# Selecting sample keys four bits a round, keeping a row buffer across stages, and moving three groups of loads

### Which function is being tuned?

```python
def dsa_core(q, qi, wi, t_pos, kidx, gather_kv, rel_bias, n_keep):      # n_keep = 256
    rel = jax.nn.relu(jnp.einsum('bthd,bsd->bths', qi, kidx))
    score = jnp.einsum('bths,bth->bts', rel, wi) * (IDX_HEADS * IDX_DIM) ** -0.5
    score = jnp.where(s_pos[None, None, :] <= t_pos[None, :, None], score, NEG)
    _, idx = lax.top_k(score, n_keep)          # the sample rows: 8 rows of 1,025 scores
    ...                                        # softmax attention over the selected keys

def modulate(x, g, shift, scale):
    return rms_norm(x, g) * (1 + scale) + shift

# every sub-layer: x += gate(c) * f(modulate(x, g, shift(c), scale(c)))
# even mixer: out = concat(attention, short convolution) @ w_out
# shift, scale, gate = split(silu(c) @ w_ada + b_ada)
# then a grouped top-2 mixture of 16 experts
```

### Which lines change?

- The sample rows' selection works on 128 rows: each of the 8 score rows is copied to 16 partitions by a product with a 0/1 table. In each of eight rounds the 16 copies of a row count against 16 guesses that differ in four bits (three in the last round); a product with a second table adds up in each copy how many of the 16 had enough, and three small operations turn that number into the next guess. The tables are made by GpSimd in the preparation stage. `finish` works on 128 rows and reads the copies from PSUM. The index weights `wi` are loaded in the selection stage.
- `MixedRows` is made once for both stages; the prompt stage ends with the load of the eighth tile's rows.
- In `stage_modulate`, GpSimd issues the loads of w_out and the gate, ahead of its memsets; sample sums, copies and adds stand one tile later, and the sample tile's squares come after the copy of tile 7.
- In `stage_project`, the slot filling is issued after the first four ada units.

```diff
@@ stage_modulate
             def _(pool):
                 if sample is not None:
+                    sample.load(pool, G, layer)
                     sample.S.gpsimd(pool)
                 pool.memset(ss[:, :, :], 1.0).then_inc(ss_filled, 1)
...
             def _(act):
-                if sample is not None:
-                    sample.load(act, G, layer)
                 act.wait_ge(ss_filled, 1)
...
-                    if sample is not None and t in (4, 5):
-                        sample.S.copy_parts(act, t - 4, 512)
-                    if sample is not None and t == 6:
+                    if sample is not None and t in (5, 6):
+                        sample.S.copy_parts(act, t - 5, 512)
+                    if sample is not None and t == 7:
                         squares(3)
                         roots(3)
...
                     sample.S.prepare(dve, G, G["smp_feat"])
+                    one(6)
                     sample.add(dve, step, 0)
-                    one(6)
+                    one(7)
                     sample.add(dve, step, 1)
                     root_inputs(3)
-                    one(7)
                     inverse(3)
                     one(8)
...
+                    if sample is not None and t in (5, 6):
+                        sample.fold(pe, t - 5)
                     if sample is not None and t in (4, 5):
-                        sample.fold(pe, t - 4)
-                    if sample is not None and t in (3, 4):
-                        sample.sum(pe, t - 3)
+                        sample.sum(pe, t - 4)
@@ stage_project
-                filling = finite_slots(sp, G, slots_filled) if fill else 0
                 if later:
                     for u in range(ADA_RING):
                         A.load(sp, G, u)
+                filling = finite_slots(sp, G, slots_filled) if fill else 0
@@ stage_even_prompt
                 X.store(sp, TILES - 2)
-                sp.wait_ge(X.stored, 16 * (TILES - 1))
+                X.load(sp, TILES - 1)
@@ stage_even_sample, preparation
-                    X.load(sp, 0)
...
-                    X.store(sp, 0)
+                    X.store(sp, TILES - 1)
@@ the four-bit rounds
+class FourBits:
+    COPIES = P // NB
+    SHIFTS = (27, 23, 19, 15, 11, 7, 3, 0)
+    ROUNDS = len(SHIFTS)
...
+    def begin(self, dve, step, sem, base):
+        self.base = base
+        for r, shift in enumerate(self.SHIFTS):
+            low = self.COPIES - 1 if shift else 7
+            step(dve.tensor_scalar(self.own[:, r:r + 1], self.place[:, :], low, shift, ALU.bitwise_and,
+                                   ALU.logical_shift_left), sem)
+        step(dve.memset(self.base[:, :], 0), sem)
+        step(dve.tensor_tensor(self.guess[:, :], self.base[:, :], self.own[:, 0:1].bitcast(U32), ALU.bitwise_or), sem)
+
+    def advance(self, dve, step, sem, r, places):
+        shift = self.SHIFTS[r]
+        each = 1.0 if shift else 0.5
+        step(dve.tensor_scalar(self.step[:, :], places[:, :], each, -1.0, ALU.mult, ALU.add), sem)
+        step(dve.scalar_tensor_tensor(self.base[:, :], self.step[:, :], shift, self.base[:, :], ALU.logical_shift_left,
+                                      ALU.bitwise_or), sem)
+        if r + 1 < self.ROUNDS:
+            step(dve.tensor_tensor(self.guess[:, :], self.base[:, :], self.own[:, r + 1:r + 2].bitcast(U32), ALU.bitwise_or), sem)
@@ stage_even_sample, selection, VectorE
+                    dve.wait_ge(wi_loaded, 16)
+                    step(dve.tensor_scalar(wi[:, :], wi[:, :], (IDXH * HD) ** -0.5, None, ALU.mult), scored)
                     dve.wait_ge(rel_loaded, 16)
...
-                    top.begin(dve, step, picked, score[:, :], PAST + 1)
-                    for b in top.BITS:
-                        top.round(dve, step, picked, b, PAST + 1)
-                    top.finish(dve, step, picked, score[:, :], PAST + 1)
+                    dve.wait_ge(copies_made, 1)
+                    copies = s_ps[:, :, :].rearrange("p a n -> p (a n)")[:, 0:W]
+                    top.begin(dve, step, picked, copies, W)
+                    F.begin(dve, step, picked, top.guess[1])
+                    for r in range(F.ROUNDS):
+                        step(dve.tensor_scalar(top.flag[:, :], top.sign[:, :], F.guess[:, :].bitcast(F32), 0.0, ALU.is_ge,
+                                               ALU.add, accum_out=top.count[:, :]), picked)
+                        step(dve.tensor_scalar(F.enough[:, :], top.count[:, :], top.need[:, :], None, ALU.is_ge), enough_made)
+                        dve.wait_ge(places_summed, r + 1)
+                        F.advance(dve, step, picked, r, n_ps[r % 2])
+                    top.finish(dve, step, picked, copies, W)
@@ the same, TensorE
+                    pe.wait_ge(scored, 1 + IDXH)
+                    for i, (a, e) in enumerate(spans):
+                        last = pe.matmul(s_ps[:, i, 0:e - a], F.copy[:, :, :].rearrange("p b j -> p (b j)"), score[0:NB, a:e],
+                                         start=True, stop=True)
+                    last.then_inc(copies_made, 1)
+                    for r in range(F.ROUNDS):
+                        pe.wait_ge(enough_made, r + 1)
+                        pe.matmul(n_ps[r % 2][:, :], F.same[:, :, :].rearrange("p b j -> p (b j)"), F.enough[:, :],
+                                  start=True, stop=True).then_inc(places_summed, 1)
```

More of the change, by code:

```diff
@@ L660, in _ @@
                     router.fold_parts(pe, TILES, NB)
-        clear_signals(nc, sems + (router.sems if router is not None else []) + (sample.sems if sample is not None else []))
+        clear_signals(nc, sems + (router.sems if router is not None else []) + (sample.sems if sample is not None else []),
+                      sample.pool_loads if sample is not None else ())
 class SampleStrips:
@@ L949, with __init__ @@
     PARTS = D // WIDE
-    def __init__(self, nc, c, G, source, tiles):
+    def __init__(self, nc, c, G, source, tiles, ring=1):
         self.w = G["x"][:, 0:TILES, :]
@@ L954, in __init__, with row @@
         self.source, self.dst, self.tiles = source, G["x_mid"], tiles
-        self.rows = tile_of(nc, c, "mixed_rows", [P, D])
-        self.sems = signals(nc, c, "out_gate_loaded w_gated mixed_loaded mixed_ready mixed_stored")
-        self.gate_loaded, self.gated, self.loaded, self.ready, self.stored = self.sems
+        self.ring = ring
+        self.rows = [tile_of(nc, c, f"mixed_rows{i}", [P, D]) for i in range(ring)]
+        self.loaded = signals(nc, c, " ".join(f"mixed_loaded{i}" for i in range(ring)))
+        self.stored = signals(nc, c, " ".join(f"mixed_stored{i}" for i in range(ring)))
+        self.own = signals(nc, c, "out_gate_loaded w_gated mixed_ready")
+        self.gate_loaded, self.gated, self.ready = self.own
+        self.sems = self.own + self.loaded + self.stored
+    def row(self, i):
+        return self.rows[i % self.ring]
     def load_gate(self, sp, G, layer):
-        sp.dma_start(self.rows[:, :], G["mod"][0, layer, 2 * D:3 * D].partition_broadcast(P)).then_inc(self.gate_loaded, 16)
+        sp.dma_start(self.rows[0][:, :], G["mod"][0, layer, 2 * D:3 * D].partition_broadcast(P)).then_inc(self.gate_loaded, 16)
     def scale(self, pool, k):
@@ L964, in scale, with wait_stored @@
             pool.wait_ge(self.gate_loaded, 16)
-        pool.tensor_tensor(self.w[:, k, :], self.w[:, k, :], self.rows[:, :], ALU.mult).then_inc(self.gated, 1)
+        pool.tensor_tensor(self.w[:, k, :], self.w[:, k, :], self.rows[0][:, :], ALU.mult).then_inc(self.gated, 1)
     def load(self, sp, i):
         at = self.tiles[i] * P
-        if i:
-            sp.wait_ge(self.stored, 16 * i)
-        sp.dma_start(self.rows[:, :], self.source[at:at + P, :]).then_inc(self.loaded, 16)
+        if i >= self.ring:
+            self.wait_stored(sp, i - self.ring)
+        sp.dma_start(self.row(i)[:, :], self.source[at:at + P, :]).then_inc(self.loaded[i % self.ring], 16)
+    def wait_stored(self, eng, i):
+        eng.wait_ge(self.stored[i % self.ring], 16 * (i // self.ring + 1))
     def store(self, sp, i):
@@ L975, in store @@
         sp.wait_ge(self.ready, self.PARTS * (i + 1))
-        sp.dma_start(self.dst[at:at + P, :], self.rows[:, :]).then_inc(self.stored, 16)
+        sp.dma_start(self.dst[at:at + P, :], self.row(i)[:, :]).then_inc(self.stored[i % self.ring], 16)
     def sum(self, pe, ps, i, j):
         if j == 0:
-            pe.wait_ge(self.loaded, 16 * (i + 1))
+            pe.wait_ge(self.loaded[i % self.ring], 16 * (i // self.ring + 1))
         m, cols = self.tiles[i], slice(j * self.WIDE, (j + 1) * self.WIDE)
@@ L983, in sum @@
             pe.matmul(ps, self.featT[:, k, m * P:(m + 1) * P], self.w[:, k, cols], start=(k == 0), stop=False)
-        return pe.matmul(ps, self.ident[:, :], self.rows[:, cols], start=False, stop=True)
+        return pe.matmul(ps, self.ident[:, :], self.row(i)[:, cols], start=False, stop=True)
     def take(self, act, ps, i, j):
```

(105 more changed lines are left out.)

13 lines of the change are left out of this document (5 added, 8 removed).

### What did one profiled run look like?

How to read it: one execution, slowest core, us unless ns; L and a number is a source line. 1 busy time by engine, 2 the same in 40 slices (tenths; PEclk the granted TensorE clock), 3 DMA queues, 4 the chain that set the end, 5 groups by cost and what they waited for, 6 DMA issues and landing times. The chain is left out here.

```text
span 4848.9 us, 47822 instructions
## 1 busy us (share of the span) xinstructions
PE 3625.0 (75%) x15367; PEld 2193.7 (45%) x15368; DVE 1770.4 (37%) x3940; ACT 897.4 (19%) x1658; POOL 611.5 (13%) x821
## 2 busy tenths in 40 slices
PE   5998578786149999399789998045778558499995
PEld 2343345563024444244368886044566423244442
DVE  3000588962641111500066664425545321411113
ACT  1000222221020000200033331113444210200001
POOL 0000432223000000100011110122211110000001
PEclk8999577887569999699988997575888768699997
DMA  6664211003167871312200000230000131575563
GB/s 229 237 204 138 83 45 46 34 25 105 43 250 268 290 248 46 126 66 81 73 31 31 31 16 2 67 92 24 18 18 2 46 101 40 196 267 205 183 213 137
DMA packets 223574, 528.35 MB, mean 109 GB/s; under 512 B 30801, under 2 KB 87977, under 8 KB 216460
## 3 DMA queue, kind: packets, MB, share of 16 engines
q1 hardware_dynamic: 197008, 443.70, 26.5%
q0 software_dynamic: 16768, 52.57, 3.2%
q10 hardware_dynamic: 9600, 29.58, 1.6%
HBM read 452.84 MB, written 85.06 MB: 111 GB/s over the span
## 5 line engine op out<-in xcount | busy, mean ns | idle before, releaser
L822 PE MATMUL z_ps<-w_cols,featT 128*128 128x438 f32 (+1 forms) x1664 | 636.4, 539 | 3.6 <-PEq L114 3.6
L822 PEld LDWEIGHTS z_ps<-w_cols,featT 128*128 128x128 f32 x1664 | 313.4, 191 | 330.7 <-issue 330.7
L2524 PE MATMUL g_ps<-wg,xT 128*128 x736 | 328.6, 600 | 1.7 <-ACT xT L2553 0.8
L2541 PE MATMUL y_ps<-wd,hT 128*128 x736 | 326.8, 597 | 1.3
L2524 PE MATMUL u_ps<-wu,xT 128*128 x736 | 323.4, 592 | 0.0
L849 DVE COPY z_cols<-z_ps 128x438 f32<-128x438 f32 (+1 forms) x52 | 32.1, 617 | 659.1 <-PE z_ps L822 547.7
L2581 DVE TENSOR_TENSOR hid<-sg,u_ps 128x512 f32<-128x512 f32 x46 | 31.6, 687 | 609.2 <-PE u_ps L2524 609.2
L1145 ACT ACTIVATE lg<-lg,nmax 128x128 f32<-128x128 f32 (+7 forms) x192 | 143.7, 748 | 553.6 <-DVE nmax L1130 553.5
L2524 PEld LDWEIGHTS g_ps<-wg,xT 128*128 128x128 f32 x736 | 141.6, 193 | 180.7 <-issue 180.7
L2524 PEld LDWEIGHTS u_ps<-wu,xT 128*128 128x128 f32 x736 | 139.8, 190 | 176.0 <-issue 176.0
L1130 DVE CUSTOM_DVE_ANT_0 lg<-lg_ps,biased 128x128 f32<-128x128 f32 (+7 forms) x192 | 139.0, 724 | 207.1 <-PE lg_ps L1104 170.5
(11 more groups left out here) (752 smaller groups left out, 5863.6 us busy)
## 6 DMA issues: line engine op xcount, KB each, us to landing
wg<-in_w_expert_gate SPq DMA_DIRECT2D x32, 2048.0 KB, 8.2
wu<-in_w_expert_up SPq DMA_DIRECT2D x32, 2048.0 KB, 9.6
wd<-in_w_expert_down SPq DMA_DIRECT2D x32, 2048.0 KB, 9.7
w_ada_later<-in_w_ada SPq DMA_DIRECT2D x40, 1024.0 KB, 5.3
y_slots<-y_rows ACTq DMA_DIRECT2D x46, 512.0 KB, 8.0
cx<-z_even SPq DMA_DIRECT2D x24, 512.0 KB, 4.6
w_cols<-in_o_w_in SPq DMA_DIRECT2D x12, 886.0 KB, 6.7
z_odd<-z_cols SPq DMA_DIRECT2D x48, 221.5 KB
```

The source lines that it names most:

```text
L822: last = pe.matmul(acc[q % 4][:, 0:n], featT[:, k, m * P:(m + 1) * P], w[i % 2][:, k, 0:n], start=(k == 0), stop=(k == KC - 1))
L2524: last = pe.matmul(ps[:, :], xT[:, j, :], wt[:, ring, j, :].rearrange("p one f -> p (one f)"), start=(j == 0), stop=(j == KC - 1))
L2541: last = pe.matmul(y_ps[:, cols], hT[:, f, :], X.down[:, ring, f, cols] .rearrange("p one f -> p (one f)"), start=(f == 0), stop=(f == FC ...
```

### How long did it take before?

| | |
|---|---|
| median of three runs | 4847.59 us (4842.32 to 4850.1) |
| profiled execution, time | 4850.46 us |
| profiled execution, span | 4848.9 us |
| mean granted TensorE clock | 0.834 |
| TensorE busy | 3625.0 us (75%) |
| VectorE busy | 1770.4 us (37%) |
| ScalarE busy | 897.4 us (19%) |
| GpSimd busy | 611.5 us (13%) |
| DMA engines, mean rate | 109 GB/s |

### Did it help?

Run time went down by 0.65%.

The changed kernel took 4812.81 us (median of 4 runs, 4809.99 to 4825.43) against 4848.85 us (4 runs, 4842.32 to 4850.32): 36.0 us less, a ratio of 0.9935 with a 95% interval of 0.9918 to 0.9953. These are the page's lines for TensorE's busy time and the 40 slices, which answer to those shown of the kernel before.

A forecast was written before the change was run, and what follows sets the result against it. Each touched stretch was taken to be held by one waiting chain, so what leaves the chain leaves the span. Selection 24, filling 9, row buffer 2 and modulation zero gave 35 us less: 4,812 us, 8 in 10 between 4,796 and 4,830.

The forecast's parts named there:

- The selection: Sample rows' selection: 31 rounds of 53.6 us become eight of 2.9 us (23 us); less copies and additions, 24 us less.
- The filling: Projection: slot filling issued behind four ada units returns 9 us of TensorE's 10.1 us wait for the first later-ada unit.
- The row buffer: Sample preparation: last tile's row load no longer precedes the small loads VectorE's chain waits for; 2 us less.
- The modulation: Modulation stage: h_tile 6 passes the moved tile, but sample tile's squares come later and memsets wait behind load issues; zero.
- The strongest way to the other side: Filling and stores starve later ada units and chunk loads, trips through TensorE take 3 us each: 17 us more, about 4,865.
- The sum: Whole kernel: 24 + 9 + 2 = 35 us less, 4,812 us.

### Why was the prediction right in its time, and what failed in its steps?

**Main cause.** The kernel became 36.0 us faster (4848.85 to 4812.81 us) because two waits became shorter for which everything behind them had to wait. In the selection, 31 one-bit rounds of 1.73 us on VectorE became 8 four-bit rounds of 2.87 us: from the last score operation to the mask's first product 64.3 us became 40.7. In the projection, TensorE no longer waits behind the slot filling for its first ada weights: the stage went from 366.2 to 353.6 us. With only these two parts in the old kernel it took 4813.13 us; with the filling alone put back in the new one 4826.18; with the one-bit rounds put back 4838.79. (Put back, the two parts cost 13.4 and 26.0 us, 39.4 together; runs of one kernel differ by 5 to 17 us, so this fits 36.0.)

**The selection, forecast at 24 us less: right, 23.7 in the chain.** The forecast built the round of the old count (1.27 us, taken to be the same for 128 partitions as for 8), four small operations and a trip through TensorE estimated at 0.8 us, 2.9 us in all. The round took 2.87 us, the count 1.28, the trip 0.75. The Trainium skill, "VectorE: DVE Perf Modes", section "Why `tensor_reduce` can't reduce along partition axis", says that the datapath streams along the free dimension and that each of the 128 partition lanes is an independent pipeline. The trace agrees: sixteen times the rows cost 0.01 us more. The copies took 4.1 us at a granted clock of 0.50 (about 4 forecast, from products at the same 0.50), and the bit patterns with the reads from PSUM and the second scaling of the index weights about 3.2 (2 forecast). The kernel with one-bit rounds put back was 26.0 us slower, in line with it.

**The filling, forecast at 9 us: the term was mis-sized, 12.6 in the trace and 13.4 in the runs.** The step said that 9 us of TensorE's 10.1 us wait for its first ada weights come back. The mechanism was right: the four units ahead of the filling land in time and the fifth does too. All 10.1 us came back, and missing was the clock. Around TensorE's wait of 10.1 us the granted clock was 0.68 on average from 124 to 140 us, so that the eight products of the first unit took 1.94 us rather than 1.06, and the sixteen behind them 7.77 rather than 6.15; with these 2.5 us the stall cost 12.6. In this kernel a wait of TensorE is to be priced with the slow products after it. The Trainium skill, "TensorE: Matmul & The Clock Gate", section "What's actually happening", has it that the default state is throttled and activity releases the throttle, to 2.4 from 1.2 GHz; the trace agrees, with the first products after the wait taking 1.94 us where the same ones took 1.06 at a granted clock of 1.00, without a wait.

**The row buffer, forecast at 2 us: this step did not hold as written.** It said that what is taken from VectorE's chain in the sample preparation, by loading the last tile's rows in the stage before, ends up in the time. VectorE's chain did start 1.8 us sooner in its block (6.3 us in, where it had been 8.1). But the block ends with TensorE's last products and the rows' store, which the forecast left out, and that store was issued 29.7 us into the block where it had been 28.8. With the rows already there, TensorE ran its first 36 products at the block's start, stood idle 8.3 us where it had been 2.2, and its next 16 products took 6.10 us instead of 3.72, at a granted clock of 0.62 where it had been 1.00. When the same products were held until VectorE had begun, the idle time was 1.2 us, the 16 products took 3.72 us at 1.00, and the store was issued at 26.0 us. So with the products placed late the block's store came 2.8 us sooner than in the kernel before, and placed early it came 0.9 us later.

These are single traces, and the slow products are not the early load's alone. In the kernel before with only the selection and the filling changed, where the rows are still loaded in this block, TensorE stood idle 3.2 us, its next 16 products took 5.41 us, and the store came at 30.8 us. Against that trace the early load is worth 1.2 us as written and 4.9 with the products held. In the time of the whole kernel no part of the 2 us can be seen: with the row buffer and the modulation's edits it took 4812.81 us, without them 4813.13.

The stage in front may also lose, since it now ends with this load. The prompt stage took 630.3 and 633.0 us in the two traces with the old order and 634.7, 635.4, 634.8 and 630.5 in the four with the early load, whose prompt stage is the same code. That code alone varies by 4.9 us, so neither a cost of the load nor its absence is shown.

**The modulation, forecast at zero: +0.3 us, no change that stands out of the spread, with gains and losses that cancel.** The forecast weighed a sooner h_tile 6 against later squares of the sample tile and memsets that wait behind load issues. The changed kernel's timeline shows both sides (start, duration, engine, line, idle before in brackets; the block starts at 1298.8 us, and at 1331.0 in the kernel before):

```profile
1299.84 1.82 POOL L1020 DMA_DIRECT2D w_out_cols<-in_e_w_out  x2
...
1319.11 1.08 PE L2247 MATMUL r_part_ps<-featT_ffn,w_router_sb 128*32 128x128 f32 x16 [3.31 <-DMA w_router_sb<-in_w_router]
...
1344.17 0.68 DVE L1034 TENSOR_TENSOR gated_rows<-smp_ps,gate_rows 8x512 f32<-8x512 f32 x1 [10.57 <-PE smp_ps L717]
...
1352.07 1.05 ACT L545 ACTIVATE sq_rows<-x 8x1024 f32<-8x1024 f32 x1
...
1356.70 0.99 PE L643 MATMUL hT_ps<-ident,h_tile 8*128 8x8 f32 x8 [3.43 <-DVE h_tile L600]
```

VectorE still waits 10.57 us for the first sample sum (12.59 before), but prepares one tile more ahead of it, and TensorE reaches the last prompt tile's transposes at 51.1 us of the block instead of 53.3. That is given back at the tail: the sample tile's squares (1352.07) come after the copy of tile 7, its h_tile is late, TensorE waits 3.43 us for it, and its transposes start 57.9 us into the block against 58.1. GpSimd's two w_out issues take 1.82 us, ScalarE's took 2.09, and the memsets behind them let ScalarE begin 3.3 us into the block against 2.5. The load of the router's weights waits for one of these memsets too and was issued 3.7 us into the block against 3.0. TensorE waited 3.31 us for it, and its first router product came 20.3 us into the block against 18.4. All four traces in which GpSimd issues the loads have this wait, 3.1 to 3.3 us, and neither of the two in which ScalarE does. In the four traces with the changed order the stage took 66.6 to 70.6 us, in the two with the old one 67.7 and 68.2.

**The strongest way to the other side, about 4,865 us: did not come about.** It had later units starved by filling and stores. No unit waited for a transfer, though DMA was busy 0.92 of the time from 140 to 160 us, and a trip through TensorE took 0.75 us where that case had 3.

**The sum** was right to 1 us (4,812 against 4812.81), and that closeness is luck in part: the filling gave 3.6 us more than forecast and the row buffer 2 less, and the interval of the measured gain reaches from 23 to 40 us. What was right without luck is where the gain lies, the selection and the projection.

### What carries over to other kernels?

A serial search on one engine is worth rows for rounds: where only 8 of 128 partitions are in use and a round is dominated by a pass along the free dimension, sixteen copies with sixteen guesses cost the same pass (1.28 us against 1.27) plus one trip through TensorE (0.75 us), and cut 31 rounds to 8, for about 7 us of copies and preparation in all. On a queue that carries both urgent and background transfers, issue the first ring of the urgent ones ahead of the bulk; here one line moved behind a loop was worth 13 us. And when a load is made early, look at what the engine does with the time: work that then runs far ahead of what it must meet next leaves a gap, and behind a gap of 8.3 us TensorE's next 16 products took 2.4 us longer. And when load issues move to another engine, look at what stands behind them there: the router's weights came 3 us too late.

### What did the runs show of the hardware that was not expected?

The same code took between 52.4 and 57.5 us in the second layer's modulation, and the longer ones go with a lower clock granted to TensorE. The windows view of that stage, in the changed kernel and then in the one with one-bit rounds, whose code there is identical:

```profile
4112.00:4169.40 57.40, 28.54 (x234) 21.84 (x234) 25.13 (x26) 22.58 (x43) 1.35 (x8) 0.53 0.29 104
```

```profile
4133.50:4185.90 52.40, 22.24 (x234) 17.14 (x234) 25.12 (x26) 22.57 (x43) 1.32 (x7) 0.72 0.31 114
```

VectorE's and ScalarE's busy times agree to 0.01 us; TensorE's is 28.54 against 22.24 us, at a granted clock of 0.53 against 0.72, and the stage takes 57.4 us against 52.4. The stage is a relay of three engines with short idle times on TensorE. The six traces gave 52.5, 57.4, 54.2, 52.4, 52.7 and 57.5 us. What decides the length in a given execution was not tried. With the prompt stage (630.3 to 635.4 us in the six) it makes up 9.3 of the 10.7 us that the profiled execution of the changed kernel lost to that of the kernel before outside the selection and the projection, and it is why stages, and not spans, were compared above.
